# A level step of a chunked scan, issued on TensorE in two parts with a dense half tile between them

### What does this kernel compute?

```python
def gated_linear_scan(q, k, v, logf, s0):
    def step(s, inp):
        qc, kc, vc, gc = inp
        b = jnp.cumsum(gc, axis=2)
        diff = b[:, :, :, None, :] - b[:, :, None, :, :]
        decay = jnp.exp(jnp.where(tri[:, :, None], diff, NEG_BIG))
        att = jnp.einsum('bhtd,bhsd,bhtsd->bhts', qc, kc, decay)
        o = (jnp.einsum('bhts,bhsv->bhtv', att, vc)
             + jnp.einsum('bhtd,bhdv->bhtv', qc * jnp.exp(b), s))
        s_new = (jnp.exp(b_end[:, :, 0, :])[..., None] * s
                 + jnp.einsum('bhsd,bhsv->bhdv', kc * jnp.exp(b_end - b), vc))
        return s_new, o
```

### What was edited?

In the first scan each `lv` step is issued as `lv_first` (heads 0 and 1, behind the waits), then the first of the half tiles that stood behind it, then `lv` (heads 2 and 3, the small sample products at levels 1 and 2, and the signal `pe_step`), then the rest of its half tiles. Only TensorE knows `lv_first`; the other engines pass it over, but they walk the same order, with the moved half tile ahead of `lv`.

```diff
     for s, k in zip(steps, behind):
-        out += [s] + parts[n:n + k]
+        inside = int(s[:2] == ("lv", 0))
+        if inside:
+            out += [("lv_first",) + s[1:]] + parts[n:n + 1]
+        out += [s] + parts[n + inside:n + k]
         n += k
...
-ONE_SIDED = ("tile", "part", "branch", "out", "stab", "exps")
+ONE_SIDED = ("tile", "part", "branch", "out", "stab", "exps", "lv_first")
...
                 kind, br, h = s
-                no = L * NSTEPS + STEP_NO[s]
-
-                pe.wait_ge(dve_step, ONE + no)
-                pe.wait_ge(act_step, ONE + no)
-                pe.sem_inc(step_began, 1)
+                heads_of = range(HEADS)
+                if kind == "lv_first":
+                    heads_of = range(0, 2)
+                elif (kind, br) == ("lv", 0):
+                    heads_of = range(2, HEADS)
+                first_part = kind == "lv_first"
+                if first_part:
+                    kind = "lv"
+                no = L * NSTEPS + STEP_NO[kind, br, h]
+
+                if heads_of[0] == 0:
+                    pe.wait_ge(dve_step, ONE + no)
+                    pe.wait_ge(act_step, ONE + no)
+                    pe.sem_inc(step_began, 1)
...
-                    for hh in range(0, HEADS, n):
+                    for hh in heads_of[::n]:
...
+                    if first_part:
+                        return
                     if h <= S_LEVELS:
                         mm = sample_products(br)
...
-                    elif what not in ONE_SIDED:
+                    elif what == "lv_first" or what not in ONE_SIDED:
                         step(L, s)
```

### Where does the old version spend its time?

One profiled execution on the slowest core, in us unless ns is written; L12 is line 12 of the kernel. 1 busy time (PEld: TensorE's weight loads), 2 busy tenths in 40 slices (PEclk: granted clock), 3 DMA queues, 4 the chain that ended last, 5 costly groups with the idle time before them and its releaser, 6 DMA issues.

```text
span 2860.9 us, 63583 instructions
## 1 busy us (share of the span) xinstructions
PE 2815.1 (98%) x25020; PEld 2770.3 (97%) x25020; DVE 1692.2 (59%) x2419; ACT 950.4 (33%) x1616; POOL 1595.2 (56%) x1466
## 2 busy tenths in 40 slices
PE   8999999999999999999999999998999999999998
PEld 7999999999999999999999999998999989999998
DVE  8654667645453578373784737755454446783645
ACT  4221233132152435151452514320412513452433
POOL 6667676656655674524455253765565556734343
PEclk9999999999999999999999999999999999999999
DMA  5796835565655655353344533364665557453532
GB/s 184 202 246 189 237 100 185 172 159 149 186 163 132 172 158 169 117 175 111 119 152 128 164 114 105 125 183 140 162 180 150 162 136 189 152 163 117 161 122 79
DMA packets 196958, 444.30 MB, mean 155 GB/s; under 512 B 13464, under 2 KB 57664, under 8 KB 195904
## 3 DMA queue, kind: packets, MB, share of 16 engines
q1 hardware_dynamic: 107360, 281.09, 30.2%
q0 software_dynamic: 40128, 125.83, 18.6%
q10 hardware_dynamic: 49248, 34.28, 4.1%
HBM read 422.64 MB, written 144.35 MB: 198 GB/s over the span
## 4 chain that ended last, share of the span: by engine, by line
PE 92%; DVE 4%; issue 1%; ACT 1%; POOL 1%; ACTq 0%; DVEq 0%; PEld 0%; POOLq 0%
PE dense L722 59%; PE SA L782 15%; PE SB L782 11%; POOL Wl L588 1%; PE SA L991 1%; PE SA L908 1%; PE SA L852 1%; PE SA L994 1%; PE SA L896 0%; PE SA L839 0%; PE SA L913 0%; POOL Wh L586 0%; PE SB L998 0%; PE SA L841 0%; DVE tmp L2170 0%
## 5 line engine op out<-in xcount | busy, mean ns | idle before, releaser
L588 POOL TENSOR_TENSOR Wl<-raw,Wh 128x512 fp32r<-128x512 f32 x620 | 854.6, 1378 | 51.7
L586 POOL TENSOR_SCALAR Wh<-raw 128x512 fp32r<-128x512 f32 x620 | 449.1, 724 | 689.1 <-PEq L727 449.2
L722 PE MATMUL dense<-Hh,Wh 128*128 128x272 f32 x2784 | 590.8, 294 | 11.4 <-POOLq L590 10.0
L722 PE MATMUL dense<-Hh,Wl 128*128 128x272 f32 x2784 | 578.6, 289 | 0.0
L722 PE MATMUL dense<-Hl,Wh 128*128 128x272 f32 x2784 | 578.0, 289 | 0.0
L722 PEld LDWEIGHTS dense<-Hh,Wh 128*128 128x128 f32 x2784 | 439.3, 190 | 21.8 <-issue 15.5
L722 PEld LDWEIGHTS dense<-Hl,Wh 128*128 128x128 f32 x2784 | 440.8, 190 | 0.0
L722 PEld LDWEIGHTS dense<-Hh,Wl 128*128 128x128 f32 x2784 | 438.7, 190 | 0.0
L651 POOL TENSOR_TENSOR Sl<-pair,Sh 128x512 fp32r<-128x512 f32 x120 | 173.8, 1465 | 421.8 <-ACT Sh L1081 421.0
L722 PE MATMUL dense<-Ah,Wh 128*128 128x272 f32 x1408 | 291.8, 289 | 0.8 <-DVE X L1807 0.7
L722 PE MATMUL dense<-Al,Wh 128*128 128x272 f32 x1408 | 290.6, 288 | 0.0
(11 more groups left out here) (466 smaller groups left out, 6302.4 us busy)
## 6 DMA issues: line engine op xcount, KB each, us to landing
raw<-wst SPq DMA_DIRECT2D x276, 512.0 KB, 3.6
w_sums<-wst POOLq DMA_DIRECT2D x36, 1536.0 KB, 13.3
w_sums<-wst POOLq DMA_DIRECT2D x18, 2048.0 KB, 16.7
pair<-wst SPq DMA_DIRECT2D x120, 256.0 KB, 3.5
pair<-w_sums SPq DMA_DIRECT2D x60, 512.0 KB, 3.7
wsum<-w_sums SPq DMA_DIRECT2D x60, 512.0 KB, 3.6
w_sums<-w_sums POOLq DMA_DIRECT2D x12, 1536.0 KB, 9.1
wsum<-wst SPq DMA_DIRECT2D x60, 256.0 KB, 2.6
```

The lines of the kernel that those rows point to most:

```text
L586: pool.tensor_scalar(Wh[:, j, cs], raw[:, j, cs], 1.0, 0.0, ALU.mult, ALU.add).then_inc(glink, 1)
L588: pool.tensor_tensor(Wl[:, j, cs], raw[:, j, cs], f32(Wh[:, j, cs]), ALU.subtract).then_inc(glink, 1)
L722: mm = pe.matmul(dps[slot][:, a, 0:HALF], w[:, ring, w0:w0 + 128], x[:, k, a * HALF:(a + 1) * HALF], start=(k == 0 and n == 0), stop=(k == ...
```

### How fast was the old version?

| | before |
|---|---|
| median of 3 runs | 2858.27 us |
| span of the profiled execution | 2860.9 us |
| TensorE matmul busy | 2815.1 us, 98% |
| TensorE weight load busy | 2770.3 us, 97% |
| VectorE busy | 1692.2 us, 59% |
| ScalarE busy | 950.4 us, 33% |
| GpSimd busy | 1595.2 us, 56% |
| share of the chain that ended last | PE 92%, DVE 4%, issue 1% |
| granted TensorE clock, 40 slices | 9 tenths or more in each |

### Did it help?

Change in run time: +0.88%.

The kernel with the change takes 2880.33 us (median of 6 runs, 2876.72 to 2883.53), the kernel before 2855.94 us (6 runs, 2849.76 to 2860.81). The ratio is 1.0088, with a 95% interval from 1.0073 to 1.0104: slower by 0.9%, some 24 us. It was forecast at 2885 us.

A forecast was written before the change was run, and what follows sets the result against it. The prediction took TensorE, busy for 98% of the span, as the bound. New waits of 34 us less 7.5 us of stalls left 27 us: 2858 + 27 = 2885 us, between 2870 and 2896.

The forecast's parts named there:

- Its mechanism: First scan, each level: one half tile, 3.1 us, moves from covering VectorE's answer to where VectorE can't start; no work removed.
- the levels with a single half tile left: Levels 3, 4, 6 and 7 of the first scan: new waits of 3.1, 3.0, 1.8 and 2.8 us per layer forecast.
- 34 us of new waits: TensorE's waits for VectorE at levels 1 to 7: about 17 us a layer, 34 us in two, all on the path.
- The first step that failed: VectorE's answers keep their earlier lengths, 6.8 us at level 3; with handovers, new waits of 15 us per layer.
- The second step that failed: Levels 2, 6, 7: VectorE evicts the inner tile (0.72 us) first, about 1 us more at each of two.
- 7.5 us of stalls in the bursts: First scan, levels' bursts of 128 small matmuls: stalls of 2.2 and 5.3 us without releaser, which may all go.
- The reason given: At a level's small matmuls: a burst half as long, behind a wait, may lose all 7.5 us of stalls.
- The strongest counter case: Both scans lose those stalls, VectorE less crowded, waits a few us per layer: about 2852 us; within 0.5% had chance 0.11.

### Why was the prediction right, and where its terms were off?

The prediction was 2885 us with a range of 2870 to 2896; measured were 2880.33 us, against 2855.94 before. Its mechanism holds. At each level TensorE runs a burst of small matmuls, and VectorE answers: it copies the results out of SA and scales queries and keys for the next level. The dense half tiles behind the burst cover that answer. The change moves one of them inside, where VectorE can't work yet; TensorE is the engine that sets the time, and nothing gives the waits back. That the total came out as close as it did is luck in part: two steps were wrong and two terms were missing, and they offset each other.

**The main cause.** The lost cover costs the time, not the cut. With the half tile moved behind the wait but the burst left whole, the kernel took 2877.43 us, 23.8 us over the 2853.63 us of the kernel before on the same chip, so the loss stands without a cut. With the burst cut and all half tiles left behind it, and 24 extra dense matmuls inside each level as filling, it took 41.8 us more than before (33 to 48 by the interval), and the filling alone is an estimated 42.4 us (3.03 us for each of the seven levels in two layers). So the cuts without the lost cover cost nothing in sum that can be told from zero, and not 24 us. In the trace after the change TensorE waits 25.8 us for VectorE in the two scans, against 1.8 us before.

**Which levels.** The prediction put most of the loss on the levels with a single half tile left. That holds: with the change at levels 3, 4, 6 and 7 alone the kernel took 2877.14 us, with it at levels 1, 2 and 5 alone 2857.99 us, against 2853.63. At level 5 the answer (4.9 us) fits under two half tiles (6.1 us), and no wait was seen there in either layer of the trace after.

**The waits were sized too large.** The prediction said 34 us of new waits; measured were 24.0. The first step that failed is the assumption that an answer's length stays when the work around it moves. It took VectorE's answers as they were before, 6.8 us at level 3 and 6.0 at level 4; with the change they took 4.9 and 4.7, and the new waits of the first layer were 1.1 and 1.6 us there, not 3.1 and 3.0. An answer can grow too: that of level 6 went from 4.3 to 5.5 us, and the wait that it led to is the longest, 3.25 us. The second step that failed is the eviction. VectorE was said to evict a tile (0.72 us) ahead of its answer at levels 2, 6 and 7, which was to add about 1 us at levels 6 and 7. It does so at level 6 alone; the tiles that end inside levels 2 and 7 are evicted by ScalarE, and level 7 led to a wait of 2.5 us where some 3.8 were forecast.

**The stalls.** 7.5 us of stalls in the bursts were expected to go; in the traces 9.1 us went, since a third stall of 1.6 us, which the prediction left out, lay in the same scans. The reason given, that a burst half as long behind a wait loses them, isn't shown. With whole bursts and the half tile behind the wait none was seen at a burst's matmuls, so the length isn't needed; with half bursts and hardly a wait there was one of 1.8 us; and before the change the stall of 5.3 us came in a burst that a wait of 0.52 us had preceded. What such a stall is made of stays open, as the trace names no releaser.

**What was left out.** Two terms were not in the sum. One is the cut itself, 0.32 us, as level 5 of the second layer shows with no wait on either side (10.43 us before, 10.75 us after): 4.5 us for fourteen. The whole kernels don't resolve it: with the burst whole the loss was 23.8 us, with the burst cut 24.4 us, each against the kernel before of its own measurement, and the intervals are wider than 4.5 us. The other is TensorE's clock, which fell to half after some waits: the granted clock was 0.50 from 549.9 to 553.2 us, after a wait of 1.69 us at a full clock, and the half tile there took 4.7 us against 3.2. By the granted clock of the two scans this is some 7.4 us after and 4.9 us before, where it followed the stalls of 1.6 and 5.3 us in the second layer: 2.5 us net.

So the total was close because the terms offset each other: waits 10 us too long, cuts and clock 7 us too few, stalls 1.6 us too few. 24.0 + 4.5 + 2.5 - 9.1 is 21.9 us, and the two scans are 22.0 us longer in the trace. The stalls are those of one long execution of the kernel before; how much of them a median run holds isn't known, and the medians differ by 24.4 us. The strongest counter case, about 2852 us, needed the waits to shrink to a few us in a layer; VectorE did get faster at levels 3 to 5, but 12.9 us of waits a layer were left.

### What carries over to other kernels?

When another engine may start only after the last part of a burst, work that is put between the parts covers nothing: count, for each step, the covering work that is left against the answer that it hides, and expect a loss where the first is the smaller. Before forecasting a wait from an answer's length, ask which other engine works beside it now and which will then: here some answers changed by 1.2 to 1.9 us, in both directions. A wait on the engine that sets the time may cost more than its length, if its clock falls after it.

### What did the runs show of the hardware that was not expected?

**VectorE's answer got shorter when GpSimd stood still.** The last operation of level 3's answer, same shape and line, took 1.59 us before and 0.62 us after. GpSimd, before:

```profile
550.92 1.29 POOL L588 TENSOR_TENSOR Wl<-raw,Wh 128x512 fp32r<-128x512 f32 x1
552.41 1.37 POOL L586 TENSOR_SCALAR Wh<-raw 128x512 fp32r<-128x512 f32 x1 [0.20 <-POOL Wl L588]
553.86 2.12 POOL L588 TENSOR_TENSOR Wl<-raw,Wh 128x512 fp32r<-128x512 f32 x1
```

and after:

```profile
552.93 1.28 POOL L591 TENSOR_TENSOR Wl<-raw,Wh 128x512 fp32r<-128x512 f32 x1
561.48 0.62 POOL L589 TENSOR_SCALAR Wh<-raw 128x512 fp32r<-128x512 f32 x1 [7.26 <-PEq L730]
```

Before, it worked 5.5 of the 6.8 us of VectorE's answer, and its own operations stretched too (0.62 to 1.37 us, 1.29 to 2.12 us). After, it had split the next weights under the inner half tile, while VectorE waited, and then stood 7.26 us until TensorE freed a slot; the whole answer fell between. The same holds with the burst left whole, where that operation also took 0.62 us; with the burst cut and the cover kept it took 1.61 us. Level 6 shows the reverse: before, GpSimd worked beside 1.0 of the 4.3 us of the answer, after the change beside 3.9 of its 5.5 us, and the scaling of the keys took 2.28 us in place of 1.22, with the same shape. The Trainium skill, "SBUF — State Buffer", section "SBUF: two separate sides", says that VectorE with two SBUF inputs and GpSimd reading SBUF take a port pair in turn, the one fully blocking the other; by that rule the trace agrees, since operations of both engines have more than one length here, and the long ones are seen only beside the other engine's work. That it is this port pair, and not another thing that the two share, no run here isolates.

**The clock after a wait.** It fell after waits of 1.69, 1.86 and 3.25 us in the first layer, not after those of 1.57, 2.10 and 2.54 us, and in the second layer, with nearly the same waits, only behind the last one, of 2.57 us (granted clock 0.50 from 2021.2 to 2024.2). Before the change it fell after the stall of 1.6 us and not after that of 2.2. The length of the wait alone doesn't tell. The Trainium skill, "TensorE: Matmul & The Clock Gate", section "What's actually happening", says that a gate sets the clock by how busy the engine has been, at one of two levels; the trace agrees with the two levels, at 0.50 and 1.00.
